# Hybrid pooling and sparse-attention trunk on eight cores: order of the up-projections, and the layout of the last output block

**Trace summary.** The page is one execution under the profiler, slowest core; times in us unless marked ns, Lnnn a source line. Parts: engine busy times, 40 slices in busy tenths (PEclk is TensorE's granted clock), DMA queues, the critical chain, the costliest instruction groups (busy, mean ns, idle before and its releaser), DMA issues.

```text
span 1303.8 us, 13150 instructions; the slowest of 8 cores (1295.3 to 1303.8 us)
## 1 busy us (share of the span) xinstructions
PE 1160.0 (89%) x5000; PEld 861.1 (66%) x5000; DVE 1037.5 (80%) x927; ACT 885.3 (68%) x913; POOL 18.2 (1%) x14
## 2 busy tenths in 40 slices
PE   4999999999999999999899999999897798877888
PEld 3667767676678777777676767666565565645555
DVE  5887878787774888888788888887787897887877
ACT  5866667666663676767666767766776676676666
POOL 0000000000000000000000000000000000000000
PEclk9899999999999999999999999999999899999999
DMA  9999999999998999999999999999999999999996
GB/s 293 332 339 340 338 343 339 338 342 340 338 337 279 336 342 339 340 340 342 336 341 344 340 338 343 340 329 345 342 341 342 316 337 341 341 344 343 342 344 229
DMA packets 44798, 435.28 MB, mean 334 GB/s; under 512 B 4976, under 2 KB 5440, under 8 KB 6848
## 3 DMA queue, kind: packets, MB, share of 16 engines
q1 hardware_dynamic: 44736, 434.45, 98.2%
HBM read 433.91 MB, written 0.52 MB: 333 GB/s over the span
## 4 chain that ended last, share of the span: by engine, by line
DMA 47%; PE 36%; DVE 8%; ACT 6%; issue 3%; SPq 0%; ACTq 0%; DVEq 0%
DMA raw<-weights 40%; PE ps L1109 19%; PE ps L1123 9%; DVE w_lo L737 6%; DMA raw<-w_out 5%; ACT w_hi L527 5%; PE ps L1096 3%; PE ps L1153 2%; DMA raw_late<-weights 2%; PE ps L1060 1%; PE ps L1132 1%; ACT tok L557 1%; DVE lo_late L737 0%; PE ps L1276 0%; DVE s L936 0%
## 5 line engine op out<-in xcount | busy, mean ns | idle before, releaser
L737 DVE TENSOR_TENSOR w_lo<-raw,w_hi 128x1024 fp32r<-128x1024 f32 (+1 forms) x596 | 819.8, 1397 | 214.4 <-ACT w_hi L527 209.2
L527 ACT ACTIVATE w_hi<-raw 128x1024 fp32r<-128x1024 f32 (+1 forms) x596 | 684.5, 1193 | 326.5 <-DMA raw<-weights 298.3
L1109 PE MATMUL ps<-w_hi,act 128*128 128x512 f32 x896 | 309.0, 426 | 72.7 <-DVE w_lo L737 69.0
L1109 PE MATMUL ps<-w_lo,act 128*128 128x512 f32 x868 | 274.2, 397 | 0.0
L1109 PEld LDWEIGHTS ps<-w_hi,act 128*128 128x128 f32 x896 | 153.9, 190 | 155.7 <-DVE w_lo L737 111.1
L1123 PE MATMUL ps<-w_hi,act 128*128 128x512 f32 x768 | 241.2, 395 | 0.0
L1109 PEld LDWEIGHTS ps<-w_lo,act 128*128 128x128 f32 x868 | 164.7, 190 | 38.7
L1123 PEld LDWEIGHTS ps<-w_hi,act 128*128 128x128 f32 x768 | 149.6, 195 | 30.5
L737 DVE TENSOR_TENSOR lo_late<-raw_late,w_hi 128x1024 fp32r<-128x1024 f32 x115 | 134.6, 1219 | 32.8 <-ACT w_hi L527 32.8
L1123 PE MATMUL ps<-w_lo,act 128*128 128x512 f32 x384 | 151.7, 395 | 0.0
L527 ACT ACTIVATE w_hi<-raw_late 128x1024 fp32r<-128x1024 f32 x115 | 113.7, 1048 | 49.6 <-DMA raw_late<-weights 34.4
(11 more groups left out here) (174 smaller groups left out, 680.5 us busy)
## 6 DMA issues: line engine op xcount, KB each, us to landing
raw<-weights SPq DMA_DIRECT2D x192, 1280.0 KB, 16.5
raw<-weights SPq DMA_DIRECT2D x30, 2048.0 KB, 23.2
raw_late<-weights SPq DMA_DIRECT2D x20, 2048.0 KB, 23.0
raw<-weights SPq DMA_DIRECT2D x16, 1072.0 KB, 20.6
raw<-weights SPq DMA_DIRECT2D x16, 1024.0 KB, 15.5
raw<-w_out SPq DMA_DIRECT2D x8, 2048.0 KB, 23.5
raw_late<-w_out SPq DMA_DIRECT2D x6, 2048.0 KB, 23.5
x<-x_t SPq DMA_DIRECT2D x8, 512.0 KB, 19.3
```

The source lines that it names most:

```text
L527: a.activation(w_hi[:, hi_place(c)], raw_of(c), ACT.Copy).then_inc(hi_done, 1)
L737: v.tensor_tensor(lo_of(c), raw_of(c), up(w_hi[:, hi_place(c)]), ALU.subtract).then_inc(split_done, 1)
L1109: m = mm(ps[:, bank + n, :], st, w[:, n * BANK:(n + 1) * BANK], start=(k.first and part == 0), stop=(k.last and part == 1))
```

**Timings so far.**

| | before |
|---|---|
| device time, median of 3 | 1305.88 us |
| profiled execution, slowest core (core 1) | span 1303.8 us |
| spans of the eight cores | 1295.3 to 1303.8 us |
| TensorE busy / VectorE / ScalarE | 89% / 80% / 68% |
| weight queue (q1), share of 16 DMA engines | 98.2% |
| HBM read | 433.91 MB, 333 GB/s over the span |
| granted TensorE clock, medians of the dies | 0.981 and 0.983 |

**Reference program.**

```python
h = rms_norm(x, norm_g)                       # x: (1, 256, 4096) float32
proj = h @ w_in                               # pool_u, pool_z, q, nsa_z, keys and values, gates
pool_out = pool_mixer(pool_u, pool_w, pool_scale) * silu(pool_z)      # (T, 2048)
nsa_out = nsa(q, k, v, gates) * silu(nsa_z)                           # (T, 2048)
gm = sigmoid(merge_g.reshape(B, T, 2, D_MODEL) + merge_bias)
y = gm[:, :, 0] * (pool_out @ w_pool_up) + gm[:, :, 1] * (nsa_out @ w_nsa_up)
return x + y @ w_out
```

**Modification.** The four `nsa_up` blocks now come ahead of the four `pool_up` blocks, and what each does with the merge gates is exchanged. The last `out` block is no longer folded and turned: TensorE multiplies by the hi and the lo part of 64 tokens separately (six matmuls a chunk in place of four), so that PSUM holds 64 tokens by 1024 columns. The residual of that block is added by two matmuls with the identity at its start. At its end ScalarE copies each of two banks to SBUF, and a store follows each copy, into an output of its own; VectorE, `tok` and the turn have no part in it. The last 16 chunks come as six transfers of two and four of one, where the last eight came in twos.

```diff
-B_Q, B_NZ, B_PZ, B_PW, B_PUP, B_NUP, B_OUT, BLOCKS = 0, 2, 4, 16, 18, 22, 26, 28
+B_Q, B_NZ, B_PZ, B_PW, B_NUP, B_PUP, B_OUT, BLOCKS = 0, 2, 4, 16, 18, 22, 26, 28
...
-FIRST_DEEP, LAST_PAIRS = START[B_US[1]], 8
+FIRST_DEEP, LAST_PAIRS, LAST_ONES = START[B_US[1]], 12, 4
...
+            def leave_last():
+
+                for n in range(NH):
+                    se.wait_ge(weights_free, N + n)
+                    a.activation(res_last[:, n * BANK:(n + 1) * BANK], ps[0:OWN, PAIR_OF[LAST_BLOCK] * NH + n, :],
+                                 ACT.Copy).then_inc(last_left, 1)
...
+                elif k.block == LAST_BLOCK:
+
+                    if k.first:
+                        pe.wait_ge(last_landed, 16)
+                        for n in range(NH):
+                            mm(ps[0:OWN, bank + n, :], ident[0:OWN, 0:OWN], res_last[:, n * BANK:(n + 1) * BANK],
+                               start=True, stop=False)
+                    for half, w in ((0, hi), (1, hi), (0, lo)):
+                        for n in range(NH):
+                            m = mm(ps[0:OWN, bank + n, :], y[:, k.kt, :, half], w[:, n * BANK:(n + 1) * BANK],
+                                   start=False, stop=False)
...
-            def turn_last(b):
-
-                pe.wait_ge(turn_read, b)
-                pe.wait_ge(o_done, PAIRS)
-                for n, (left, bank) in enumerate(((left_first, TURNED), (left_second, SIDE))):
-                    pe.wait_ge(left, b + 1)
-                    for i in range(4):
-                        m = mm(ps[:, bank, i * OWN:(i + 1) * OWN], tok[:, (4 * n + i) * P:(4 * n + i + 1) * P],
-                               fold[:, 0:OWN], start=True, stop=True)
-                    m.then_inc(block_turned, 1)
```

More of the change, by code:

```diff
@@ L128, in stream @@
     for i in range(4):
+        chunks += block("nsa_up", B_NUP + i, UT)
+    for i in range(4):
         chunks += block("pool_up", B_PUP + i, UT)
-    for i in range(4):
-        chunks += block("nsa_up", B_NUP + i, UT)
     for i in range(2):
@@ L157 @@
 CMP_AT = CMP_END - 8
-FIRST_DEEP, LAST_PAIRS = START[B_US[1]], 8
+FIRST_DEEP, LAST_PAIRS, LAST_ONES = START[B_US[1]], 12, 4
 def counts():
-    deep = [4] * ((N - LAST_PAIRS - FIRST_DEEP) // 4)
-    return [2] * (FIRST_DEEP // 2) + deep + [2] * (LAST_PAIRS // 2)
+    deep = [4] * ((N - LAST_PAIRS - LAST_ONES - FIRST_DEEP) // 4)
+    return [2] * (FIRST_DEEP // 2) + deep + [2] * (LAST_PAIRS // 2) + [1] * LAST_ONES
 COUNTS = counts()
@@ L256, with trunk @@
 GATE_SIG = [ATT_AT[-1] + EXP + 4, END[MERGES[-1]] + USE_HI]
-ACT_LEAVES = range(B_PUP, B_NUP)
+ACT_LEAVES = range(B_NUP, B_PUP)
 LAST_BLOCK = BLOCKS - 1
 TAIL = 24
-def trunk(nc, x_t, x_res, weights, w_out, table, small, out):
+def trunk(nc, x_t, x_res, x_last, weights, w_out, table, small, out, out_last):
     at = [(nc.sbuf_base + 63) // 64 * 64]
@@ L286, in trunk @@
     y = view("y", act_at, [P, KT, OWN, 2], F32R)
-    res = view("res", act_at + 16384, [P, 2, 512])
-    out_t = view("out_t", act_at + 20480, [P, 2, 512])
+    res = view("res", act_at + 16384, [P, 512])
+    out_t = view("out_t", act_at + 18432, [P, 512])
+    res_last = view("res_last", act_at + 20480, [OWN, WIDTH])
     zone = region(32768)
@@ L373, in trunk @@
     raw_landed = [sem(f"raw_landed{i}") for i in range(LANDED)]
-    res_landed, out_stored = sem("res_landed"), sem("out_stored")
+    res_landed, last_landed, last_left, out_stored = (
+        sem(n) for n in ("res_landed", "last_landed", "last_left", "out_stored"))
     hi_done, split_done, weights_free = sem("hi_done"), sem("split_done"), sem("weights_free")
@@ L428, in bank_place @@
         return slice(places[N - 1] + n * BANK, places[N - 1] + (n + 1) * BANK)
-    def out_half(n):
-        return slice(n * BANK // NH, (n + 1) * BANK // NH)
     def landed(c):
@@ L457, in unscaled @@
     def unscaled(b):
-        return b in (B_PW, B_PW + 1) or b >= B_PUP
+        return b in (B_PW, B_PW + 1) or b >= B_NUP
     with nc.Block() as block:
@@ L481, in _ @@
                     sp.dma_start(res[:], x_res).then_inc(res_landed, 16)
+                    sp.dma_start(res_last[:], x_last).then_inc(last_landed, 16)
             sp.wait_ge(turn_read, B_OUT + 1)
-            sp.dma_start(out[:, 0], out_t[:, 0]).then_inc(out_stored, 16)
+            sp.dma_start(out, out_t[:]).then_inc(out_stored, 16)
             for n in range(NH):
-                sp.wait_ge(turn_read, LAST_BLOCK + n + 1)
-                sp.dma_start(out[:, 1, out_half(n)], out_t[:, 1, out_half(n)]).then_inc(out_stored, 16)
+                sp.wait_ge(last_left, n + 1)
+                sp.dma_start(out_last[:, n * BANK:(n + 1) * BANK], res_last[:, n * BANK:(n + 1) * BANK]).then_inc(
+                    out_stored, 16)
             sp.wait_ge(out_stored, 16 * (1 + NH))
@@ L539, in square_x @@
                              ACT.Square).then_inc(sq_done, 1)
+            def leave_last():
[3 more added lines that the diff above has]
+                                 ACT.Copy).then_inc(last_left, 1)
             def leave(b):
+                if b == LAST_BLOCK:
+                    leave_last()
+                    return
                 se.wait_ge(weights_free, END[b] + 1)
@@ L587, in use_hi @@
                                  ACT.Copy).then_inc(pool_hi, 1)
-                if B_NUP <= b < B_OUT:
-                    i = b - B_NUP
+                if B_PUP <= b < B_OUT:
+                    i = b - B_PUP
                     se.wait_ge(y_sum, i + 1)
-                    a.activation(y[:, tile_range(b, B_NUP), :, 0], tmp[:].rearrange("p (a t) -> p a t", t=OWN),
+                    a.activation(y[:, tile_range(b, B_PUP), :, 0], tmp[:].rearrange("p (a t) -> p a t", t=OWN),
                                  ACT.Copy).then_inc(y_hi, 1)
@@ L747, in leave @@
             def leave(b):
-                if b in ACT_LEAVES:
+                if b in ACT_LEAVES or b == LAST_BLOCK:
                     return
-                dve.wait_ge(weights_free, END[b] + 1 + (b == LAST_BLOCK))
+                dve.wait_ge(weights_free, END[b] + 1)
                 if b:
@@ L802, in use @@
                     v.tensor_tensor(tmp3, tmp3, silu_pz[:, tile_range(b, B_PW), :], ALU.mult).then_inc(pool_gated, 1)
-                elif B_PUP <= b < B_NUP:
-                    if b == B_PUP:
+                elif B_NUP <= b < B_PUP:
+                    if b == B_NUP:
                         dve.wait_ge(m_gate, 4)
-                    sl = gate[:, 0, tile_range(b, B_PUP), :]
+                    sl = gate[:, 1, tile_range(b, B_NUP), :]
                     v.tensor_tensor(sl, sl, turned, ALU.mult).then_inc(turn_read, 1)
-                elif B_NUP <= b < B_OUT:
-                    i = b - B_NUP
-                    tiles = tile_range(b, B_NUP)
+                elif B_PUP <= b < B_OUT:
+                    i = b - B_PUP
+                    tiles = tile_range(b, B_PUP)
                     if i:
                         dve.wait_ge(y_hi, i)
-                    v.tensor_tensor(tmp3, turned, gate[:, 1, tiles, :], ALU.mult).then_inc(turn_read, 1)
+                    v.tensor_tensor(tmp3, turned, gate[:, 0, tiles, :], ALU.mult).then_inc(turn_read, 1)
                     dve.wait_ge(turn_read, b + 1)
-                    v.tensor_tensor(tmp3, tmp3, gate[:, 0, tiles, :], ALU.add).then_inc(y_sum, 1)
+                    v.tensor_tensor(tmp3, tmp3, gate[:, 1, tiles, :], ALU.add).then_inc(y_sum, 1)
                 else:
-                    i = b - B_OUT
                     dve.wait_ge(res_landed, 16)
[L819 to L825, removed]
+                    v.tensor_tensor(out_t[:], ps[:, TURNED, :], res[:], ALU.add).then_inc(turn_read, 1)
             def use_lo(b):
@@ L832, in use_lo @@
                     v.tensor_tensor(m[:, :, :, 1], tmp3, up(m[:, :, :, 0]), ALU.subtract).then_inc(pool_lo, 1)
-                if B_NUP <= b < B_OUT:
-                    dve.wait_ge(y_hi, b - B_NUP + 1)
-                    m = y[:, tile_range(b, B_NUP), :, :]
+                if B_PUP <= b < B_OUT:
+                    dve.wait_ge(y_hi, b - B_PUP + 1)
+                    m = y[:, tile_range(b, B_PUP), :, :]
                     v.tensor_tensor(m[:, :, :, 1], tmp3, up(m[:, :, :, 0]), ALU.subtract).then_inc(y_lo, 1)
@@ L1067, in multiply @@
                         pe.wait_ge(split_done, SPLITS[c] + n)
-                        for part, w in enumerate((w_hi[:, bank_place(HI_AT, n)], lo_of(c, n))):
-                            m = mm(ps[:, PAIR_OF[k.block] * NH + n, :], stacked(y[:, k.kt, :, :]), w, start=False,
-                                   stop=(part == 1))
+                        wide = w_hi[:, bank_place(HI_AT, n)]
+                        for i, (half, w) in enumerate(((0, wide), (1, wide), (0, lo_of(c, n)))):
+                            m = mm(ps[0:OWN, PAIR_OF[k.block] * NH + n, :], y[:, k.kt, :, half], w, start=False,
+                                   stop=(i == 2))
                         m.then_inc(weights_free, 1)
```

(22 more changed lines are left out.)

**Outcome.** About level: a run takes 0.37% more time than it did.

Measured beside each other in 22 runs each, the kernel takes 1310.61 us after the change and 1305.62 us before it. The ratio is 1.0037, with a 95% interval of 1.0022 to 1.0052: slower by 5.0 us, where 1.1 us less was forecast. Medians here are of all executions, while a ratio leaves out those in which one die ran over 1% longer at a lower clock, so a ratio need not be the quotient of two medians.

A forecast was written before the change was run, and what follows sets the result against it. The prediction took the stream of weights to bound the kernel (98% DMA). Its terms, -2.4 - 2.1 + 3.4 = -1.1 us, gave 1304.4 us, range 1300.8 to 1307.6.

The forecast's parts named there:

- the stall's term: Start of pool_up: TensorE's wait for the pooled operand, with the DMA share falling, goes; -2.4 us.
- the block's: Last output block: six matmuls a chunk make TensorE's matmuls end at 1302.3, 3.4 us later than before.
- the tail's: After the last matmul: a copy of 0.61 and a store of about 2.2 replace the longer ending, saving 2.1 us.
- the 50.2 of the forecast: Last block: first four chunks land at 1252.1, multiplying starts 2.3 us later, takes 47.9 and ends at 1302.3.
- 1.7 was estimated: Last block: the residual's float32 matmuls take about 1.7 us, estimated from the turn's small ones.
- its rival case: Last block: clock at 0.91 to 0.95, six matmuls take 1.5 us, TensorE ends 7 us later: 1308 us; slower given 0.13.
- about 2.2 was taken for the store: End of the kernel: after a copy of 0.61 us, a store of about 2.2 us, 2.8 in all.
- smaller last transfers do nothing: End of the last block: smaller last transfers don't help, since TensorE is behind by then; no time counted.

**Why the prediction was wrong.**

It added up three terms: -2.4 us because a stall ahead of the first up-projection goes, -2.1 us because the tail behind the last matmul is shorter, +3.4 us because six matmuls a chunk put TensorE behind in the last block; sum -1.1 us. Measured were +5.0 us. Against the means of the eight cores in one profiled execution each, the three terms came out at +2.0, -1.6 and +4.7 us. So of the 6.2 us that the sum missed, 4.4 lie in the stall's term, 1.3 in the block's and 0.5 in the tail's.

- **The main cause of the slowdown: TensorE becomes the bound of the last block.** This was foreseen as a mechanism and mis-sized. From the landing of the block's first transfer to the last matmul the change takes 51.6 us instead of 46.8, mean of the eight cores: 4.7 us before rounding, where 3.4 was forecast. With the block's new layout alone, and the old order of the up-projections, the kernel is slower by a ratio of 1.0024 (1.0009 to 1.0038), about 3.2 us; the block's 4.7 us less the tail's 1.6 give as much. With the whole change but four matmuls a chunk (one product left out) it is at 0.9985 (0.9971 to 0.9999), against 1.0037 with six.
- **Where the 1.3 us of that term were missed.** On five of the eight cores the block takes 50.6 us, close to the 50.2 of the forecast; the residual's four matmuls are 1.93 us of it, where 1.7 was estimated. On the other three it takes 52.2 to 53.8 us, which is 1.0 us in the mean of the eight: there the residual and the block's first 24 matmuls together take 9.2 to 10.8 us instead of 7.6. On core 5 after the change the windows show why:

```profile
1248.00:1252.00 4.00, 3.87 (x6) 1.06 (x7) 4.00 (x5) 2.28 (x4) 0.00 (x0) 0.60 1.01 332
1252.00:1256.00 4.00, 4.00 (x12) 2.13 (x11) 3.13 (x4) 2.92 (x3) 0.00 (x0) 0.55 0.98 342
1256.00:1260.00 4.00, 4.00 (x25) 2.93 (x24) 1.67 (x2) 2.96 (x3) 0.00 (x0) 1.00 0.99 334
```

A granted clock of 0.60 and 0.55 is a mix of 1.2 and 2.4 GHz: 12 matmuls in 4 us instead of 25. TensorE had been idle for 1.50 us just before; but core 4, idle for 1.68 us at the same place, kept the full clock, so what brings the slow stretch is left open. In a block with slack it costs nothing that can be seen: in the kernel before, cores 2, 6 and 7 were at 0.89 from 1246 to 1262, and the block took 47.0, 46.6 and 46.3 us there, with a mean of 46.8. In a block that TensorE bounds it goes straight to the end. The prediction had a slow clock only in its rival case, at 0.91 to 0.95 through the whole block; measured was a short slow stretch on three cores and the full clock behind it.
- **The step that failed most: the stall's 2.4 us were taken as reaching the end.** The stall did go, and the stream did gain: summed over the DMA records, 360 MB had landed at 1067.8 us instead of 1069.3, mean of the cores, so 1.5 us (343 MB: 1017.7 and 1017.8). But the engines do not wait for bytes, they wait for a transfer to be whole on all 16 DMA engines. The first and the last of a transfer's 16 parts land about 3 us apart at 500 us and 7 to 8 us apart at 990. In the kernel before, the spread fell to 2.9 us (the transfer whole at 1030) just when the stall had let the queue run down; the reading is that the DMA engines that were ahead stood idle while those behind caught up. Without the stall it stays at 9 to 10 us until the end. So the 16 parts of the last block's first transfer land about 1.5 us earlier on average, and yet the last of them lands 2.0 us later: the gain is used up by the spread.
- **What supports this.** With the order of the up-projections changed and nothing else, the kernel gains nothing (ratio 1.0007, 0.9988 to 1.0027, where the forecast 2.4 us would be 0.9982), and the spread in the last block is 12.0 us. With the same swap and one transfer held back near the place of the old stall, the spread is 4.7 us, the first transfer of the last block is whole 2.4 us earlier, and the ratio is 0.9988 (0.9975 to 1.0000). In the full change the same hold brought the spread to 4.6 us, but the timed ratio stayed at 1.0043 (1.0022 to 1.0064). So the drift and its reset are shown, and so is that the swap brings no 2.4 us; how much of the 5.0 us the spread makes is left open. The timed runs put it at 0.7 to 2.2 us, depending on the pair of kernels and on whether medians or means over the cores are taken, and that is no more than their noise. What makes some DMA engines fall behind the others was not tried.
- **The shorter tail: right in kind, 0.5 us too large.** From the last matmul to the end there are 3.3 us instead of 4.9, so 1.6 us are saved where 2.1 was forecast. The copy took the expected 0.6 us, but from its end to the end of the span there are 2.7 us, where about 2.2 was taken for the store.
- **That smaller last transfers do nothing was right.** With the old sizes put back in the changed kernel the ratio is 1.0048 (1.0028 to 1.0069), inside the noise of the change's 1.0037; the last matmul ends about 10 us after the last landing either way.

The Trainium skill, page DMA: Bandwidth & Descriptors, section "Why a DMA increments its semaphore by 16 and not by 1", says that a DMA runs on up to 16 engines that finish independently, each adding one to the semaphore when its own data has landed. This case's traces agree: each transfer has 16 landings, 4.6 us apart from first to last in the last block before the change and 10.2 us after it.

**What to carry to other kernels.**

Before a stage behind a saturated stream is given more matmuls, compare its time a chunk with the time between landings: here 1.39 us against 1.54 left only 0.15 us a chunk. Then add up the whole block. Its first transfer brings four chunks at once, and the last data lands about 42 us after it; 32 chunks, one turn (1.73 us) and one residual (1.93 us) take TensorE 48.2 us, and it starts 2.4 us after the landing. So even at the full clock it ends at 50.6 us, and the end had moved from the last landing to TensorE. A shorter tail has to cost less than it saves: 1.6 us of tail cost 4.7 us of block. And a gap in the DMA share is not simply lost time: when a wait is for whole transfers, look at how far apart their parts land before counting the gap as a gain.

**What the runs showed of the hardware.**

- The parts of one transfer on the 16 DMA engines drift apart while the queue never runs dry, in all eight traces: about 3 us at 500 us, 6 to 8 at 900, and 10 to 12 in the last block where nothing let the queue run down. One hold that lowered the DMA share to between 0.8 and 0.95 for 10 to 20 us took it from 7.3 and 8.8 us to 3.0 and 3.1 (two kernels, means of the cores), and 200 us later it was still under 5.
- The same happens earlier, without any hold. In the kernel before, the spread is 6.9 us at 402 us and 2.3 us at 417, and the windows of core 1 show the DMA share falling just there:

```profile
400.00:410.00 10.00, 10.00 (x72) 9.35 (x70) 5.43 (x4) 4.84 (x5) 0.00 (x0) 0.95 0.83 285
410.00:420.00 10.00, 10.00 (x73) 9.24 (x71) 2.99 (x2) 2.28 (x3) 0.00 (x0) 1.00 0.70 219
```

- Six matmuls of 512 columns take the same 1.39 us a chunk with 64 stationary columns as with 80 before; the number of stationary columns did not show in the rate.
- A float32 matmul of 64 by 512 is recorded as two instructions, and two of them took 1.93 us at the full clock, where eight with 64 moving columns took 1.73 us.
